# Dealing the last four pool chunks' matmuls out between out-projection matmuls in layer 0

**Trace summary.** One profiled execution on the slowest core, in us unless ns is written; L12 is line 12 of the kernel. 1 busy time (PEld: TensorE's weight loads), 2 busy tenths in 40 slices (PEclk: granted clock), 3 DMA queues, 4 the chain that ended last, 5 costly groups with the idle time before them and its releaser, 6 DMA issues.

```text
span 2653.9 us, 44821 instructions; the slowest of 8 cores (2636.4 to 2653.9 us)
## 1 busy us (share of the span) xinstructions
PE 2458.6 (93%) x12944; PEld 1152.9 (43%) x12944; DVE 1593.9 (60%) x2284; ACT 1384.3 (52%) x2706; POOL 984.6 (37%) x1106
## 2 busy tenths in 40 slices
PE   2788999999999999999999999999999999999997
PEld 0333444444444444454454444544544544544543
DVE  6554858575767666547548448347456465465473
ACT  2444545554555454545547537546556466465462
POOL 2442727262636352322215316215324333243151
PEclk7898999999999999999999999999999999999999
DMA  9999958685867766326335335236245245253352
GB/s 225 155 217 241 203 176 206 177 210 169 204 188 197 198 168 217 124 76 240 111 115 178 117 131 205 79 138 213 76 150 193 86 143 187 76 193 117 112 181 97
DMA packets 63019, 430.58 MB, mean 162 GB/s; under 512 B 6976, under 2 KB 6976, under 8 KB 24768
## 3 DMA queue, kind: packets, MB, share of 16 engines
q1 hardware_dynamic: 50544, 325.47, 37.4%
q0 software_dynamic: 6192, 41.42, 11.7%
q10 hardware_dynamic: 6048, 60.82, 6.3%
HBM read 418.25 MB, written 73.40 MB: 185 GB/s over the span
## 4 chain that ended last, share of the span: by engine, by line
PE 78%; DMA 9%; ACT 8%; issue 4%; DVE 2%; ACTq 0%; POOL 0%; SPq 0%; DVEq 0%; POOLq 0%
PE ps L298 39%; PE ps L336 18%; PE ps L419 5%; DMA wslot<-wbf 5%; PE ps L444 4%; PE ps L492 4%; DMA wslot<-wall 3%; PE ps L281 2%; ACT win L648 2%; ACT win L657 1%; PE ps L391 1%; PE ps L460 1%; PE ps L452 1%; ACT sq L557 1%; ACT ta L605 1%
## 5 line engine op out<-in xcount | busy, mean ns | idle before, releaser
L298 PE MATMUL ps<-hn,wslot 128*128 128x512 bf16 x5632 | 1241.3, 382 | 62.0 <-DMA wslot<-wall 23.4
L805 DVE SCALAR_TENSOR_TENSOR ta<-ps,par_s,ta 128x511 f32<-128x511 f32 (+1 forms) x1408 | 961.8, 742 | 292.1 <-ACT ulast L610 251.9
L298 PEld LDWEIGHTS ps<-hn,wslot 128*128 128x128 bf16 x5632 | 553.1, 98 | 744.0 <-issue 95.3
L605 ACT ACTIVATE ta<-ps,par_s 128x512 f32<-128x512 f32 x704 | 543.3, 777 | 498.1 <-PE ps L298 497.4
L336 PE MATMUL ps<-actb,wslot 128*128 128x512 bf16 x2816 | 674.8, 387 | 3.2 <-DMA wslot<-wall 2.7
L980 POOL TENSOR_TENSOR actb<-ta 128x512 bf16<-128x512 f32 x352 | 452.2, 1285 | 423.1 <-ACT ta L589 417.9
L336 PEld LDWEIGHTS ps<-actb,wslot 128*128 128x128 bf16 x2816 | 269.5, 99 | 339.5 <-issue 54.7
L970 POOL TENSOR_TENSOR ta<-ta,corr 128x4 f32<-128x4 f32 x308 | 101.4, 329 | 743.5 <-DVE ta L805 742.6
L557 ACT ACTIVATE sq<-h 128x512 bf16<-128x512 f32 x320 | 189.0, 623 | 258.9 <-PE ps L281 118.4
L1066 POOL TENSOR_TENSOR win<-win,etab_s 128x512 bf16<-128x512 f32 x120 | 139.0, 1158 | 338.9 <-ACT win L648 338.9
L589 ACT ACTIVATE ta<-ta 128x512 f32<-128x512 f32 x352 | 223.7, 635 | 56.4 <-POOL ta L970 49.3
(11 more groups left out here) (77 smaller groups left out, 1393.1 us busy)
## 6 DMA issues: line engine op xcount, KB each, us to landing
wslot<-wbf SPq DMA_DIRECT2D x205, 1024.0 KB, 6.0
wslot<-wbf SPq DMA_DIRECT2D x120, 704.0 KB, 4.3
wbf<-wall POOLq DMA_DIRECT2D x21, 1024.0 KB, 17.9
hmid<-h ACTq DMA_DIRECT2D x8, 2048.0 KB, 9.5
h<-hmid ACTq DMA_DIRECT2D x16, 1024.0 KB, 8.7
out<-h ACTq DMA_DIRECT2D x8, 2048.0 KB, 9.5
wslot<-wall POOLq DMA_DIRECT2D x11, 1024.0 KB, 29.0
wbf<-wslot SPq DMA_DIRECT2D x11, 1024.0 KB, 16.6
```

Of the source, the lines that this page charges most:

```text
L298: mm = pe.matmul(ps[ch % 6][:, :], wslot[s][:, kc * 512 + sub * 128: kc * 512 + sub * 128 + 128], hn[:, kc, :], start=(kc == 0), stop=(kc ...
L605: act.activation(out=TA[k % 4][:, ag, :], in_=ps[ch % 6][:, :], func=AF.Identity, bias=pc(cb_col(l, jj, ag)), scale=pc(cw_col(l, 2, jj, ag ...
L805: dve.scalar_tensor_tensor(out=TA[k % 4][:, ag, sh:512], in0=ps[ch % 6][:, 0:512 - sh], scalar=pc(cw_col(l, tap, jj, ag)), in1=TA[k % 4][: ...
```

**Starting point.**

| what | us |
|---|---|
| median of 3 runs (lowest to highest) | 2650.93 (2650.65 to 2651.7) |
| the profiled execution's own time | 2654.97 |
| its span on the slowest core (core 2) | 2653.9 |
| spans of the 8 cores | 2636.4 to 2653.9 |
| TensorE matmul busy | 2458.6 (93%) |
| VectorE busy | 1593.9 (60%) |
| ScalarE busy | 1384.3 (52%) |
| GpSimd busy | 984.6 (37%) |

**Computes.**

```python
def pool_mixer(h, w, b, scale):
    ...
    for gi, win in enumerate(POOL_WINDOWS):     # 2, 4, 8, 16
        ...
        mean = (c - lo) / count[None, :, None]
        outs.append(mean - hf[..., sl])
    p = jnp.stack(outs, axis=2).astype(h.dtype)
    y = jnp.einsum('bsgc,gcd->bsgd', p, w) + b
    return y.reshape(B, S, D) * scale

def conv_glu_ffn(h, w_in, conv_w, conv_b, w_out):
    u = h @ w_in
    c = ...                                      # depthwise causal conv, width 3
    a, g = c[..., :D_FF], c[..., D_FF:]
    return (a * jax.nn.silu(g)) @ w_out

def reference(...):
    for i in range(DEPTH):
        hn = rms_norm(h, norm_mix[i])
        mix = pool_mixer(hn, ...) if i % N_MIXERS == 0 else swa_sink_attention(hn, ...)
        h = h + mix
        hn = rms_norm(h, norm_ffn[i])
        h = h + conv_glu_ffn(hn, ...)
    return rms_norm(h, norm_f)
```

**Change tried.** On TensorE, the twelve out-projection matmuls 68 to 79 move ahead of pool chunks 4 to 7, and five out-projection matmuls (80 to 99) follow each of these chunks. The eight "N" norm matmuls and their out-projection matmuls are therefore 20 numbers later, and the plain stretch at the end is 36 matmuls instead of 56. On VectorE, the third addition of the out-projection comes ahead of all pool additions, and the fourth comes after six of them; the fifth still follows all eight.

```diff
@@ pool_window (tensor_program)
                 for c in range(8):
                     norm_mm("P", f + 2, c)
                     out_projection(f, 44 + 3 * c, 47 + 3 * c)
-                pool_mms(m, 4, 8)
                 out_projection(f, 68, 80)
+                for j in range(4):
+                    pool_mms(m, 4 + j, 5 + j)
+                    out_projection(f, 80 + 5 * j, 85 + 5 * j)
                 for c in range(8):
                     norm_mm("N", m, c)
-                    out_projection(f, 80 + 5 * c, 85 + 5 * c)
-                out_projection(f, 120, 176)
+                    out_projection(f, 100 + 5 * c, 105 + 5 * c)
+                out_projection(f, 140, 176)
@@ pool_window (vector_program)
                 ffn_add(f, 0)
                 unit_out(m, 0)
                 ffn_add(f, 1)
-                for j in range(4):
-                    pool_add(m, j)
                 ffn_add(f, 2)
-                for j in range(4, 8):
+                for j in range(6):
                     pool_add(m, j)
                 ffn_add(f, 3)
+                for j in range(6, 8):
+                    pool_add(m, j)
                 ffn_add(f, 4)
```

**Effect.** The kernel now needs 0.89% less time.

The changed kernel is faster: the ratio of its time to that of the kernel before is 0.9911, 95% interval 0.9897 to 0.9925.

A forecast was written before the change was run, and what follows sets the result against it. TensorE was taken as the bound in the pool windows. Removing 5.0 to 6.2 us, less new waits, nets 3.5 to 4.7 us per window; six windows plus 1 us for the first make about 25 us: 2626 us, 2614 to 2641.

The forecast's parts named there:

- slow matmuls: In each pool window, the twelve out-projection matmuls behind the last four chunks lose 1.2 to 2.4 us after the idle time.
- idle term: TensorE waits for evictions in each pool window, 2.83 us at chunk 5 and 0.98 us at chunk 7; should go.
- new waits: Out-projection groups wait for VectorE additions: the eighth 1.1 us for the sixth addition, the sixth perhaps 0.4 us for the fourth.
- first window: The first of seven pool windows is followed by long weight waits, so only 1 us of its gain was counted.
- slower case: The new wait lowers the clock through the tail and weight loads come later still: 2657 us, chance of slower 0.03.

**Why the prediction was right.**

**Main cause.** TensorE is the engine that sets the time, and before the change it stood still in each pool window, twice, until ScalarE had evicted earlier pool chunks from the banks that the last four chunks share with them: 21.9 us in six windows on the slowest core. Behind this the granted clock fell, and the twelve matmuls that followed ran at 0.51 and 0.68 of full speed in two windows read. The change fills the first wait with these twelve out-projection matmuls and spaces the chunks; the chunk waits are gone, the clock is 1.00 from the second window to the seventh, and these six windows shrank from 51.30 to 46.62 us on average on the slowest core, 28.1 us together, and by 25.9 us on the average of the eight cores. The time fell from 2650.8 to about 2626 us.

**Both halves are needed.** With VectorE's new order of additions alone the ratio was 1.000; with TensorE's new order alone 1.0082, slower, because the fifth and sixth out-projection groups then wait 2.65 and 2.94 us for additions that stand behind pool additions. With both the ratio is 0.9911. This holds for chunks that are dealt out. With only the twelve matmuls moved ahead and the chunks left back to back, VectorE's old order was not run; the timeline with its new order (fourth pool addition ended at 714.99 us, matmul 88 started at about 714.76) gives an estimate of 1 us of waiting per window for it.

**What was lost in a window.** The prediction took 3.8 us of idle time and 1.2 to 2.4 us of slow matmuls, 5.0 to 6.2 us. From the first matmul of the last four chunks to the first norm matmul behind the twelve there were 10.12 us in one window (729.41 to 739.53) and 11.35 us in the one before it (600.64 to 611.99), for 20 matmuls worth 4.32 us at 0.216 us: 5.8 and 7.0 us lost. The slow matmuls were right: to the start of the next matmul the twelve took 3.80 and 5.03 us and are worth 2.59, so 1.2 and 2.4 us (from the printed lengths that the prediction names, 3.97 and 5.19, it would be 1.4 and 2.6). The idle term was too small: the waiting cost 4.6 us, not 3.8. A matmul is shown as 0.38 us long while the next starts 0.216 us after it, so the idle time that the timeline prints begins 0.16 us after the engine could have started the next one, and each wait costs 0.16 us more than it shows; the rest of the difference is in chunks that ran slower than the pace (from the start of the last chunk's two matmuls to the next one 0.81 us instead of 0.43). The Trainium skill, "TensorE: Matmul & The Clock Gate", section "Step-by-step: what each phase is for", says the same of the pair: a matmul's drain overlaps the next one's fill, so back-to-back matmuls of 512 columns start about 216 ns apart though one alone takes longer. This trace agrees (61 matmuls in 13.33 us, one shown as 0.38 us).

**The clock.** It fell to 0.51 and 0.68, averages of a stretch at the two levels 1.2 and 2.4 GHz, behind 6.3 us in which TensorE ran only the eight matmuls of four chunks (729.41 to 735.73). It stayed at 1.00 behind single waits of 1.06 us (the change) and 1.08 us (the twelve matmuls ahead, chunks back to back). The Trainium skill's same page, section "HAM oscillation — how this bites in real kernels", describes such a loss for a wait for DMA that recurs each round, after which the next matmuls start at the lower clock. The trace before shows the same behind a wait for ScalarE, with the twelve matmuls taking 3.80 and 5.03 us instead of 2.6.

**The new waits.** The prediction gave 1.1 us to the eighth out-projection group, which needs the sixth addition, and 0.4 us to the sixth group. The trace shows 1.06 and 0.35 us, with the hidden 0.16 us each about 1.7 us. Moving the sixth addition ahead of the eight normalisations took the first away and shortened each of the six windows by 1.22 us, so that estimate was right both in place and in size, and the time won there was not given back to weight loads.

**The sum.** Net 3.5 to 4.7 us a window were predicted; 4.1 to 5.3 us were measured on the slowest core: the idle term was 0.8 us too small, and the new waits 0.2 us. Against this the first window was given 1 us. On the slowest core it gained 0.6 us (63.20 to 62.65 us), but before and after its chain ends in weight loads, and the in-projection behind it took 2.1 us longer (83.07 us against 81.01); on the average of the eight cores it is 0.2 us gained and 0.7 lost. Also, the prediction read its terms on the core whose windows were in sum the longest (28.1 us gained in six), and the average core gained 25.9. These misses partly cancel. That 25 us were forecast where about 24 were measured is therefore in part luck; the mechanism is not.

**The other side.** The forecast's slower case was a clock that falls through the tail behind the new wait, with weight loads late as well. The clock there was 1.00, and the in-projections of the slowest core waited 7.1 us in the stretch of the six windows, against 7.3 before. A clock that fell was seen behind longer waits: with TensorE's order alone two of them reached 2.65 and 2.94 us, in one window the clock behind the first was 0.69 over the next 4.85 us, and that kernel was slower.

**What the change could have been.** Only the twelve matmuls ahead, with the four chunks still back to back and VectorE in its new order, give windows of 46.52 to 46.62 us, the same as the change. Dealing out five matmuls behind each chunk saves the 1.08 us that the last chunk then waits, and pays it again in the tail, where fewer matmuls are left behind the last norm matmul to cover normalisation (1.06 us of waiting). The changed kernel with the sixth addition moved forward keeps the saving: windows of 45.40 us, ratio 0.9867.

**What to carry to other kernels.**

Moving independent matmuls into a wait of the engine that sets the time gave back the wait, the slow matmuls behind it, and the 0.16 us by which each printed wait here was too short. Count also what the moved work covered where it stood, since the wait turns up there: 1.06 us of it did here. Reorder the engines that release the buffers in the same step: TensorE's order, good with VectorE's new order, made the kernel slower than before without it. Before dealing work out finely, try moving one block: here the block alone, with VectorE's new order, gave the whole gain.

**What the runs showed of the hardware.**

Waits of like length behaved differently. With TensorE's order alone each window has one wait of 2.65 us and one of 2.94 us. On the slowest core, in six windows, slow matmuls followed both waits in two windows, the first alone in two, and the second alone in two: in one window the clock read 0.69 behind the first and 1.00 behind the second, where five matmuls took their usual 1.24 us, and in the next window the five behind the second wait took 2.29 us and those behind the first were not slow. Another core has a window with the same two waits in which the clock was 1.00 all through and which lasted 52.01 us, against 53.34 to 55.39 us on the slowest core. So the length of the one wait does not tell which will be followed by slow matmuls. Before the change, too, the same chunk waits in successive windows were followed by twelve matmuls of 5.19 and 3.97 us. What decides between them was not settled.

Each wait cost 0.16 us more than the profile prints: with the wait of 1.06 us gone, each window was 1.22 us shorter.
